# RWKV scan: products over 64 token rows paired in one contraction over 128 partitions

### What is the reference?

```python
def wkv_scan(r, decay, k, v, kk, b, s0, reverse):
    xs = tuple(jnp.moveaxis(t.astype(jnp.float32), 1, 0) for t in (r, decay, k, v, kk, b))

    def step(s, inp):
        r_t, w_t, k_t, v_t, kk_t, b_t = inp
        sa = jnp.einsum('bhvk,bhk->bhv', s, -kk_t)
        s = s * w_t[:, :, None, :] + sa[..., None] * b_t[:, :, None, :] + v_t[..., None] * k_t[:, :, None, :]
        return s, jnp.einsum('bhvk,bhk->bhv', s, r_t)

    s, ys = lax.scan(step, s0, xs, reverse=reverse)
    return jnp.moveaxis(ys, 0, 1), s

def wkv_bidir(prep, s0s):
    ...
    yf, sf = wkv_scan(r, df, kf, v, kk, bf, s0s[0], False)
    yb, sb = wkv_scan(r, db, kb, v, kk, bb, s0s[1], True)
    return yf + yb, sf, sb
```

### What does the change do?

B's scores go to the other half of the partitions (`swapped_quad`), and with them the inverse, z and sa. `sa` of one head then lies beside V of the same head on the other 64 partitions, in one tile `values`; the masked B-R and Q-R matrices share `mats_r`, and the token rows of Q and B share `key_rows`. In `outputs` the two products of y and the two of the state over tokens become one each, over 128 partitions, and the state's come first. Q's rows are turned in the step that uses them; DVE's masked R matrices and ScalarE's copies of V and sa are written in two halves of 64 partitions; `keyed` of the second direction comes after the last `join` on PE.

```diff
@@ -1523,6 +1523,19 @@
     return ins
 
 
+def side_rows(side):
+    return slice(C * side, C * side + C)
+
+def swapped_quad(pe, out, lhsT, rhs, start=True, stop=True):
+    for side in range(2):
+        r = side_rows(side)
+        ins = pe.matmul(out[side_rows(1 - side)], lhsT[r], rhs[r], start=start, stop=stop)
+    return ins
+
 def turn_quad(pe, m, out, src):
 
     return quad(pe, out, src, m.const("ident64"))
@@ -1554,7 +1567,7 @@
     def both_scores(n, d, lhs, bank):
         for hp in range(HP):
             out = m.half_bank(d, bank)[:, 2 * C * hp:2 * C * hp + 2 * C].rearrange("p (a n) -> p a n", a=2)
-            ins = quad(pe, out, chunk(n, d, lhs, hp), pair(n, d, hp))
+            ins = (swapped_quad if lhs == "B" else quad)(pe, out, chunk(n, d, lhs, hp), pair(n, d, hp))
         return ins
 
     def scores(n, ds):
@@ -1566,11 +1579,11 @@
         both_scores(0, d, "Q", 1).then_inc(sem["scored"], s.one("scored"))
 
     def turns(n, ds):
+        if n not in FIRST_TOUCH:
+            return
         for d in ds:
             for hp in range(HP):
-                if n in FIRST_TOUCH:
-                    turn_quad(pe, m, m.place(d, 2, 0, hp), chunk(n, d, "V", hp))
-                ins = turn_quad(pe, m, m.place(d, 2, 1, hp), chunk(n, d, "Q", hp))
+                ins = turn_quad(pe, m, m.place(d, 2, 0, hp), chunk(n, d, "V", hp))
             ins.then_inc(sem["rows_turned"], s.one("rows_turned"))
 
     def lower(n, lv):
@@ -1598,12 +1611,17 @@
                                   m.far_inv_t(d, n)[:, hp, :], 1 - d)
             ins.then_inc(sem["n_done"], s.one("n_done"))
 
-    def b_rows(n):
+    def key_rows(n, x):
         for d in range(2):
-            if n == 0:
+            if x == "Q":
+                pe.wait_ge(sem["b_rows"], 4 * n + d + 1)
+            elif n == 0:
                 pe.wait_ge(sem["tok_out"], s.next("tok_out"))
             for hp in range(HP):
-                ins = turn_quad(pe, m, m.place(d, 2, 0, hp), chunk(n, d, "B", hp))
+                for side in range(2):
+                    r, o = side_rows(side), side_rows(side if x == "Q" else 1 - side)
+                    ins = pe.matmul(m.key_places(d)[o, hp, side, :], chunk(n, d, x, hp)[r], m.const("ident64")[r],
+                                    start=True, stop=True)
             ins.then_inc(sem["b_rows"], s.one("b_rows"))
 
     def scores_q(n, d):
@@ -1613,16 +1631,18 @@
             pe.wait_ge(sem["masked"], d + 1)
         both_scores(n, d, "Q", 3).then_inc(sem["scored_q"], s.one("scored_q"))
 
-    def keyed(n):
-        for d in range(2):
-            pe.wait_ge(sem["state"], s.next("state"))
-            if n + 1 < STEPS:
-                pe.wait_ge(sem["tok_out"], s.next("tok_out"))
-            for hp in range(HP):
-                quad(pe, m.place(d, 2, 0, hp), chunk(n, d, "K", hp), m.state(d)[:, hp, :], start=True, stop=False)
-                ins = quad(pe, m.place(d, 2, 0, hp), m.mats_qk(d, n)[:, hp, :], m.tok_v(d, n)[:, hp, :],
-                           start=False, stop=True)
-            ins.then_inc(sem["z_done"], s.one("z_done"))
+    def keyed(n, d):
+        pe.wait_ge(sem["state"], s.next("state"))
+        if n + 1 in FIRST_TOUCH:
+            pe.wait_ge(sem["tok_out"], s.next("tok_out"))
+        for hp in range(HP):
+            z = m.place(d, 2, 0, hp)
+            swapped_quad(pe, z, chunk(n, d, "K", hp), m.state(d)[:, hp, :], start=True, stop=False)
+            for side in range(2):
+                r = side_rows(side)
+                ins = pe.matmul(z[side_rows(1 - side)], m.mats_qk(d, n)[r, hp, :], m.values(d, n)[r, hp, side, :],
+                                start=False, stop=True)
+        ins.then_inc(sem["z_done"], s.one("z_done"))
 
     def solve(n):
         for d in range(2):
@@ -1638,12 +1658,14 @@
             if n == STEPS - 1:
                 pe.wait_ge(sem["y_out"], s.next("y_out"))
             for hp in range(HP):
-                y, new = m.place(d, 3, 0, hp), m.place(d, 3, 1, hp)
-                quad(pe, y, m.state(d)[:, hp, :], chunk(n, d, "R", hp), start=True, stop=False)
-                quad(pe, y, m.tok_v(d, n)[:, hp, :], m.mats_qr(d, n)[:, hp, :], start=False, stop=False)
-                quad(pe, y, m.sa(d)[:, hp, :], m.mats_br(d, n)[:, hp, :], start=False, stop=True)
-                quad(pe, new, m.tok_q(d, n)[:, hp, :], m.tok_v(d, n)[:, hp, :], start=True, stop=False)
-                ins = quad(pe, new, m.tok_b(d)[:, hp, :], m.sa(d)[:, hp, :], start=False, stop=True)
+                for side in range(2):
+                    pe.matmul(m.place(d, 3, 1, hp)[side_rows(side)], m.key_rows(d)[:, hp, side, :],
+                              m.values(d, n)[:, hp, side, :], start=True, stop=True)
+            for hp in range(HP):
+                for side in range(2):
+                    pe.matmul(m.place(d, 3, 0, hp)[side_rows(side)], m.values(d, n)[:, hp, side, :],
+                              m.mats_r(d, n)[:, hp, side, :], start=True, stop=False)
+                ins = quad(pe, m.place(d, 3, 0, hp), m.state(d)[:, hp, :], chunk(n, d, "R", hp), start=False, stop=True)
             ins.then_inc(sem["s_done"], s.one("s_done"))
 
     both_scores(0, 0, "B", 3)
@@ -1661,8 +1683,9 @@
         if n:
             outputs(n - 1)
         join(n, 0)
-        b_rows(n)
+        key_rows(n, "B")
         lower(n, 1)
+        key_rows(n, "Q")
         if more:
             scores_q(n + 1, 0)
         join(n, 1)
@@ -1678,8 +1701,9 @@
         if more:
             turns(n + 1, [0, 1])
         lower(n, 4)
-        keyed(n)
+        keyed(n, 0)
         join(n, 4)
+        keyed(n, 1)
         solve(n)
         if more:
             lower(n + 1, 0)
@@ -1695,11 +1719,14 @@
         return act.activation(out, in_, ACT.Copy, scale=scale)
 
     def token_rows(n, ds):
+        if n not in FIRST_TOUCH:
+            return
         for d in ds:
             act.wait_ge(sem["rows_turned"], s.next("rows_turned"))
-            if n in FIRST_TOUCH:
-                copy(m.tok_v(d, n), m.part(d, 2, 0))
-            copy(m.tok_q(d, n), m.part(d, 2, 1)).then_inc(sem["tok_out"], s.one("tok_out"))
+            for side in range(2):
+                r = side_rows(side)
+                ins = copy(m.values(d, n)[r, :, side, :], m.part(d, 2, 0)[r])
+            ins.then_inc(sem["tok_out"], s.one("tok_out"))
 
     def lower(w=C):
         for d in range(2):
@@ -1712,10 +1739,10 @@
     lower()
     for n in range(STEPS):
         more = n + 1 < STEPS
+        lower()
         for d in range(2):
-            act.wait_ge(sem["b_rows"], s.next("b_rows"))
-            copy(m.tok_b(d), m.part(d, 2, 0)).then_inc(sem["tok_out"], s.one("tok_out"))
-        lower()
+            act.wait_ge(sem["b_rows"], 4 * n + d + 3)
+            copy(m.key_rows(d), m.key_places(d)).then_inc(sem["tok_out"], s.one("tok_out"))
         lower()
         lower()
         if more:
@@ -1726,7 +1753,10 @@
             copy(m.z(d), m.part(d, 2, 0), -1.0).then_inc(sem["z_out"], s.one("z_out"))
         for d in range(2):
             act.wait_ge(sem["sa_done"], s.next("sa_done"))
-            copy(m.sa(d), m.part(d, 2, 1)).then_inc(sem["sa_out"], s.one("sa_out"))
+            for side in range(2):
+                r = side_rows(1 - side)
+                ins = copy(m.values(d, n)[r, :, side, :], m.part(d, 2, 1)[r])
+            ins.then_inc(sem["sa_out"], s.one("sa_out"))
         if more:
             lower()
 
@@ -1763,9 +1793,16 @@
     def scored(d, bank, of):
         return m.half_bank(d, bank).rearrange("p (h a n) -> p a h n", h=HP, a=2)[:, "RK".index(of)]
 
+    def masked_r(n, d, bank, other):
+        for side in range(2):
+            r = side_rows(1 - side if other else side)
+            ins = dve.tensor_tensor(m.mats_r(d, n)[r, :, side, :], scored(d, bank, "R")[r],
+                                    mask("upto" if d == 0 else "from")[r], ALU.mult)
+        return ins
     def read_queries(n, d, bank):
         dve.tensor_tensor(m.mats_qk(d, n), scored(d, bank, "K"), mask("before" if d == 0 else "after"), ALU.mult)
-        return dve.tensor_tensor(m.mats_qr(d, n), scored(d, bank, "R"), mask("upto" if d == 0 else "from"), ALU.mult)
+        return masked_r(n, d, bank, 0)
 
     def read_scores(n, d):
         dve.wait_ge(sem["scored"], s.next("scored"))
@@ -1774,7 +1811,7 @@
         dve.tensor_copy(m.at(d), scored(d, 3, "K")).then_inc(sem["at_out"], s.one("at_out"))
         dve.scalar_tensor_tensor(m.inv_t(d, n), scored(d, 3, "K"), -1.0, mask("up1" if d == 0 else "lo1"), ALU.mult, ALU.mult) \
             .then_inc(sem["dve_step"], s.one("dve_step"))
-        dve.tensor_tensor(m.mats_br(d, n), scored(d, 3, "R"), mask("upto" if d == 0 else "from"), ALU.mult)
+        masked_r(n, d, 3, 1)
         if n == 0:
             read_queries(n, d, 1).then_inc(sem["dve_step"], s.one("dve_step"))
             dve.wait_ge(sem["dve_step"], s.made("dve_step"))
...
```

(24 more changed lines are left out.)

### What does the profiler show before the change?

How to read it: one execution, slowest core, us unless ns; L and a number is a source line. 1 busy time by engine, 2 the same in 40 slices (tenths; PEclk the granted TensorE clock), 3 DMA queues, 4 the chain that set the end, 5 groups by cost and what they waited for, 6 DMA issues and landing times.

```text
span 2111.4 us, 37997 instructions
## 1 busy us (share of the span) xinstructions
PE 2070.1 (98%) x16402; PEld 1676.8 (79%) x16402; DVE 1298.2 (61%) x2504; ACT 507.4 (24%) x1072; POOL 195.6 (9%) x212
## 2 busy tenths in 40 slices
PE   8999999999999999999999999999999999999999
PEld 5854589994688888875665667899998777889999
DVE  4657656644788787856655564488543554239874
ACT  2225542321200000005434543100012244303100
POOL 0002123320000000002422241000000000000000
PEclk9999999999999999999999999999999999999999
DMA  8212610001444433342212221455555522344453
GB/s 329 98 62 75 225 43 4 4 4 41 169 152 146 160 134 134 131 179 95 80 60 80 80 81 60 184 176 171 178 170 205 185 81 100 102 158 151 169 177 123
DMA packets 42415, 261.60 MB, mean 124 GB/s; under 512 B 5111, under 2 KB 6791, under 8 KB 14088
## 3 DMA queue, kind: packets, MB, share of 16 engines
q1 hardware_dynamic: 38448, 249.59, 34.0%
q10 hardware_dynamic: 2904, 6.40, 0.8%
q0 software_dynamic: 896, 3.18, 0.4%
HBM read 257.54 MB, written 1.08 MB: 122 GB/s over the span
## 4 chain that ended last, share of the span: by engine, by line
PE 94%; DVE 3%; ACT 1%; DMA 1%; issue 1%; POOL 0%; SPq 0%; ACTq 0%; DVEq 0%
PE pairs L319 27%; PE bank L319 14%; PE pairs L188 14%; PE pairs L1983 12%; PE bank L1514 4%; PE pairs L3020 4%; PE pairs L1514 4%; PE pairs L2106 1%; DMA ring_sb<-weights 1%; PE pairs L518 1%; PE pairs L2948 1%; PE bank L2075 1%; PE bank L2932 1%; PE bank L2051 1%; PE bank L2021 1%
## 5 line engine op out<-in xcount | busy, mean ns | idle before, releaser
L1983 PE MATMUL pairs<-h_sb,ring_sb 128*128 128x512 f32 (+1 forms) x784 | 263.6, 491 | 0.0
L1983 PEld LDWEIGHTS pairs<-h_sb,ring_sb 128*128 128x128 f32 x784 | 146.6, 190 | 105.7 <-issue 92.8
L188 PE MATMUL pairs<-h_sb,ring_sb 128*128 128x256 f32 (+1 forms) x720 | 221.6, 466 | 0.9 <-DVE h_sb L746 0.9
L188 PEld LDWEIGHTS pairs<-h_sb,ring_sb 128*128 128x128 f32 x720 | 135.3, 190 | 84.4 <-issue 72.7
L319 PE MATMUL pairs<-mid 128*128 128x128 f32 (+1 forms) x1304 | 197.1, 306 | 0.0
L319 PEld LDWEIGHTS pairs<-mid 128*128 128x128 f32 x1304 | 179.4, 191 | 10.1
L319 PE MATMUL bank<-mid 128*128 128x256 f32 x544 | 122.0, 379 | 0.0
L319 PE MATMUL pairs<-h_sb,ring_sb 128*128 128x128 f32 (+1 forms) x784 | 117.3, 301 | 3.3 <-ACT h_sb L660 2.7
L319 PEld LDWEIGHTS bank<-mid 128*128 128x128 f32 x544 | 103.4, 190 | 14.1
L319 PEld LDWEIGHTS pairs<-h_sb,ring_sb 128*128 128x128 f32 x784 | 104.8, 191 | 11.1 <-ACT h_sb L660 3.3
L400 DVE TENSOR_TENSOR mid<-ring_sb 128x512 f32<-128x512 f32 (+1 forms) x105 | 71.7, 683 | 66.1 <-PE pairs L319 40.2
(11 more groups left out here) (578 smaller groups left out, 3617.4 us busy)
## 6 DMA issues: line engine op xcount, KB each, us to landing
ring_sb<-weights SPq DMA_DIRECT2D x217, 1024.0 KB, 4.9
lora_w<-side SPq DMA_DIRECT2D x32, 512.0 KB, 3.7
g_up_w<-gates SPq DMA_DIRECT2D x16, 256.0 KB, 3.9
x_sb<-tokens ACTq DMA_DIRECT2D x1, 2048.0 KB, 11.8
mid<-bias_table POOLq DMA_DIRECT2D x1, 1536.0 KB, 8.0
const_table<-consts ACTq DMA_DIRECT2D x1, 1200.0 KB, 9.0
const_table<-cond_rows SPq DMA_DIRECT2D x1, 1024.0 KB, 10.2
mid<-bias_table POOLq DMA_DIRECT2D x1, 1024.0 KB, 11.8
```

The costliest lines, as they stand in the source:

```text
L188: last = pe.matmul(out, w[:, k, c, :], rhs(j * kt + k), start=(j == 0 and k == 0), stop=(j * kt + k == k_end - 1))
L1983: ins = pe.matmul(m.pairs[:, at % 2, c, 0:T], w[:, k, c, :], m.h[:, k, TOK - T:TOK], start=(k == 0), stop=(k == 7))
```

### How fast was the old version?

| | before |
|---|---|
| time, median of 3 (lowest to highest) | 2112.19 us (2110.14 to 2115.12) |
| the profiled execution: its time, its span | 2113.38 us, 2111.4 us |
| PE busy in the span | 2070.1 us, 98% |
| DVE, ACT, POOL busy | 61%, 24%, 9% |
| granted TensorE clock, mean | 0.995 |
| from 278 to 476 us (with the scan): PE, DVE, ACT, POOL busy | 190.15, 111.20, 58.43, 55.32 of 198.00 us |

### What was expected?

TensorE was taken to bound the scan. Three steps with V turns gain about 1.6 us, four without 0.65, the last 2.0: 9.4 us, hence 2102.8 us, range 2096 to 2108.

### Faster or slower?

The kernel now needs 1.4% more time.

The changed kernel took 2141.44 us (median of 4, 2139.95 to 2146.12) against 2111.16 before: ratio 1.0144, 95% interval 1.0123 to 1.0165, 30 us slower. The prediction had 2102.8 us.

A forecast was written before the change was run, and what follows sets the result against it.

The forecast's parts named there:

- A 128-row tile costs what a 64-row one does: In `outputs`, 160 records a step become 96 at 29 ns each, saving 1.86 us a step, 14.9 us in eight.
- Four more DVE instructions a step add 1.3 us: DVE writes masked R matrices in halves of 64 partitions; instructions follow each other every 0.33 us, adding 1.3 us a step.
- PE waits 0.3 to 1.3 us for the fourth join: Before the fourth joins DVE had only 0.32 us idle and covering turns shrink, so PE waits 0.3 to 1.3 us.
- The join hidden behind `keyed`: Putting `keyed` of the second direction behind the last join hides the DVE join before `solve`, 0.30 us and its handover.
- ScalarE's split copies and the later z: ScalarE's copies in halves and the later z were to cost perhaps 0.1 us a step.
- The rival: Stacked tiles cost twice as much at 64 columns, nothing saved, seven steps pay 0.7 us DVE wait: 2117 us; slower 0.04.

The follow-up runs named there:

- run 16: Not a label of a run: "run" is a verb here, for products of 128-row tiles that run 16 records of equal shape in a row.

### Why was the prediction wrong?

**Main cause.** The change was forecast 9.4 us faster and is 30 us slower, for two reasons. The larger is on DVE: the new layout needs each masked R matrix in two instructions of 64 partitions, four more in every step, exactly in the chain that PE waits for in front of the fourth of the five levels' joins; PE's granted clock was lower with these waits, 0.92 in the mean of the scan against 0.99. With these masks written whole, and everything else as changed, the kernel took 2118.41 us, ratio 1.0024 instead of 1.0144, about 25 us of the loss. Put alone into the kernel before, the halves cost 15 us (2126.39 us). The changed kernel has lost, besides, products that kept PE busy at that place: even with whole masks it waits 3.8 us there, where the kernel before waits 0.6. The smaller reason is on PE: stacked products of 128 rows alternate with products of 64 rows. With whole masks in both, grouping the shapes took the kernel from 2118.41 to 2101.69 us, 17 us. With both undone it was 12 us faster than the kernel before.

The kernels with whole masks put one head's masked values in the wrong slot, and those with grouped shapes leave the state's share out of y. They price the causes; none of them is a kernel that could be used.

**"A 128-row tile costs what a 64-row one does": right in a run of equal tiles, wrong in the order of this kernel.** The row that I relied on, 69 ns a record for 128-row tiles of 128 columns, comes from products that run 16 records of equal shape in a row. Such runs do go at 32 to 36 ns a record of 64 columns here, the share of a switch included. But in `outputs` the stacked product of each head pair is followed by the quad with the state (two matmuls of 64 rows), and four records then took 0.26 us instead of the 0.12 us of equal shapes: about 0.15 us for each switch, 8 for each direction, 2.3 us a step. So 96 records took 5.05 us where 160 had taken 4.66 and I had put 2.80. With as many matmuls grouped by shape `outputs` took 3.4 us. This fits a sentence of the Trainium skill, TensorEngine Tiling (Array Packing), Key Properties: "Changing tiling mode (not just tile) drains the TensorE". The trace agrees in that the cost comes with each change of shape, about 0.15 us; that it is a drain is not seen in it. The trace of before held a hint: the chain has 1.08 us for the 32 records behind the 32-row tiles of the last level and 0.93 us for the next 32 of equal shape.

```profile
398.35 1.08 PE bank L1514 x32
399.43 0.93 PE pairs L1514 x32
```

**"Four more DVE instructions a step add 1.3 us": the right term, under-sized.** I priced the second half at the 0.33 us that whole instructions of the same columns need. But the piece of one whole instruction and a pair of halves took 1.22 us, where it and one whole mask take 0.67, so each of the four splits in a step added 0.55 us, 2.2 us in all. The Trainium skill, VectorE: DVE Perf Modes, "Two Vector instructions with no wait between them", gives a model: an instruction whose input or output starts in another group of 32 partitions than the last one in the same memory is held until all earlier ones are finished. The trace agrees: where the start moves to the other half of the partitions the interval was 0.44 us, just over the duration of 0.42 to 0.43, while whole instructions of 0.41 to 0.42 us follow each other after 0.34.

**"PE waits 0.3 to 1.3 us for the fourth join": right place, too small.** The prediction counted 0.3 us in the steps that still turn V and 1.3 in four others, 6.1 us in all. PE waited 13.7 us over eight steps, 1.7 a step, and 0.6 us before. The prediction had seen that the turns which covered this place were going away; what it had too small was DVE's added time in front of it. With whole masks 3.8 us of these waits are left.

**The clock was missing from the sum, a term put at nothing.** I took every stretch at full clock, as it was before (0.99 in the scan). In the changed kernel PE had waits next to small matmuls, and the granted clock went to 0.50 behind them, in one step from 389 to 392 us, where groups of four took 0.21 us instead of 0.12. The scan had 0.92 in the mean. Moving four of a step's DVE halves behind the join, with the same work on all engines, cut PE's waits on DVE by 5.7 us, brought the clock to 0.98 and the kernel to 2124.18 us, 17 us less. That the clock carries the rest is inferred from these rows. By an estimate from the means of the granted clock and the pace of the groups at either level (0.12 and 0.21 us), the lower clock cost at most some 12 us more in the changed kernel than with whole masks. Adding products to the gap, 6.5 us of work for 6.5 us of waiting, gave 4 us less, which is within the uncertainty, so the clock's share by itself stays unmeasured.

**The join hidden behind `keyed`: right.** The prediction put 0.30 us a step on moving the second direction's `keyed` behind the last join. Before, PE waited 2.4 us there in eight waits; in the changed kernel none of them is in the list. ScalarE's split copies and the later z, put at 0.1 us a step, came to 1.4 us in five waits.

**Direction and rival.** The rival was stacked tiles at twice the cost, 2117 us. In effect this held for half of the stacked records and also doubled the 64-row ones beside them, but because of their order and not of their height, and the DVE term that I had joined to it at 0.7 us a step was the larger one. With the two causes removed the kernel was 12 us faster, near the 9.4 us of the forecast. That is no confirmation of the sum: it was measured with part of the computation left out, and no run shows a kernel with right results that reaches it.

### What carries over to other kernels?

Price a tile shape by its neighbours: fusing small products into taller tiles paid here only where the tall ones ran in a row; alternating with shorter ones, 96 records took longer than 160. When a new layout splits an elementwise instruction over partition halves, price the split at more than one whole instruction (0.55 us here for one of 0.34), and look whether it lies in front of a wait that already has no slack. Idle time on TensorE amid small matmuls must be counted with the clock that follows it, since in the changed kernel such waits, 1.7 us a step in the mean, came with a mean granted clock of 0.92 instead of 0.99.

### What did the runs show of the hardware?

- A switch between 128*64 and 64*64 tiles cost about 0.15 us at full clock, in either direction: four records from start to start 0.26 us, against 0.12 us where shapes stay equal. Runs of 16 records of 128*64 took 0.51 to 0.57 us, the share of a switch included.
- Where DVE's instructions moved to the other half of the partitions they started 0.44 us apart, whole ones of 128x256 elements 0.34 us: splitting one adds 0.55 us instead of 0.33.
- The granted clock fell from 1.00 to 0.50 after 6 us in which PE was busy for 4.66 us, with no single wait over 1.14 us; it averaged 0.50 over the next 3 us and 0.97 over the 3 us behind them.
